# The bf16 copy of layer 1's recurrent state: from ScalarE's queue to GpSimd's

### Which function is being tuned?

```python
def step(s, inp):
    qc, kc, lfc, vc = inp
    b = jnp.cumsum(lfc, axis=1)
    q_t = qc * jnp.exp(b)
    k_t = kc * jnp.exp(-b)
    scores = jnp.where(causal, jnp.einsum('bihd,bjhd->bhij', q_t, k_t), 0.0)
    o = jnp.einsum('bhij,bjhe->bihe', scores, vc) + jnp.einsum('bihd,bhde->bihe', q_t, s)
    b_last = b[:, -1]
    s = jnp.exp(b_last)[..., None] * s + jnp.einsum('bjhd,bjhe->bhde', kc * jnp.exp(b_last[:, None] - b), vc)
    return s, o
```

### What was edited?

The copy of the state leaves ACT's step and becomes the first thing of POOL's step, with the same waits (the state's update of this step, the output matmuls of the step before) and the same signal. Nothing else is edited.

```diff
 def hg_step_act(K, seg, g, ch):
     S, L = K.S, K.L
     p, half = ch // 2, ch % 2
-    K.act.wait_ge(S["h_st"], seg, g, ch)
-    if ch > 0:
-        K.act.wait_ge(S["h_o"], seg, g, ch - 1)
-    elif g > 0:
-        K.act.wait_ge(S["h_o"], seg, 0, 15)
-    K.nc.scalar.copy(out=flat(hg_state16(K, g, ch + 1)), in_=flat(K.Shg[:, HH * g:HH * g + HH, :])).then_inc(S["h_s16"](seg, g, ch), 1)
     if half == 0 and p > 0:
         hg_sq_act(K, seg, g, p - 1)
     if half == 1 and p > 0:
@@
 def hg_step_pool(K, seg, g, ch):
+    S = K.S
     p, half = ch // 2, ch % 2
+    K.pool.wait_ge(S["h_st"], seg, g, ch)
+    if ch > 0:
+        K.pool.wait_ge(S["h_o"], seg, g, ch - 1)
+    elif g > 0:
+        K.pool.wait_ge(S["h_o"], seg, 0, 15)
+    K.nc.gpsimd.tensor_copy(out=flat(hg_state16(K, g, ch + 1)), in_=flat(K.Shg[:, HH * g:HH * g + HH, :])).then_inc(S["h_s16"](seg, g, ch), 1)
     if half == 0 and p >= 2:
         hg_out_pool(K, seg, g, p - 2)
```

### Where does the old version spend its time?

How to read it: one execution, slowest core, us unless ns; L and a number is a source line. 1 busy time by engine, 2 the same in 40 slices (tenths; PEclk the granted TensorE clock), 3 DMA queues, 4 the chain that set the end, 5 groups by cost and what they waited for, 6 DMA issues and landing times.

```text
span 2479.1 us, 33113 instructions; the slowest of 8 cores (2465.5 to 2479.1 us)
## 1 busy us (share of the span) xinstructions
PE 2013.1 (81%) x10953; PEld 1079.8 (44%) x10953; DVE 1201.8 (48%) x2424; ACT 980.8 (40%) x1881; POOL 328.0 (13%) x442
## 2 busy tenths in 40 slices
PE   2476877999897777779999486589998877689995
PEld 0243653666453356536665133234443433334442
DVE  6867444663353334446641477346622434446622
ACT  2245314662254331226530355335514545335511
POOL 4835000000010110000000005000000111100000
PEclk9887677999998675589999598689998988589997
DMA  6051553432421124334425740434323312034322
GB/s 143 18 109 50 124 117 65 76 61 42 78 52 26 35 73 111 107 72 69 69 36 93 235 77 1 90 69 76 58 49 67 66 26 35 18 67 77 60 49 90
DMA packets 118069, 175.61 MB, mean 71 GB/s; under 512 B 14720, under 2 KB 86528, under 8 KB 117120
## 3 DMA queue, kind: packets, MB, share of 16 engines
q0 software_dynamic: 27360, 105.92, 25.2%
q1 hardware_dynamic: 82096, 63.38, 9.0%
q10 hardware_dynamic: 8448, 4.20, 0.6%
HBM read 246.02 MB, written 32.76 MB: 112 GB/s over the span
## 4 chain that ended last, share of the span: by engine, by line
PE 62%; DVE 14%; ACT 10%; issue 6%; DMA 4%; POOL 3%; SPq 0%; DVEq 0%; ACTq 0%; POOLq 0%
PE ps L292 13%; PE ps L286 13%; PE ps L309 12%; PE ps L1912 5%; PE ps L1564 5%; DVE arena L225 3%; ACT arena L190 3%; PE ps L2310 2%; PE ps L753 2%; PE ps L1903 2%; DVE Shg L2221 1%; PE ps L1253 1%; PE ps L2128 1%; PE ps L2127 1%; DVE arena L795 1%
## 5 line engine op out<-in xcount | busy, mean ns | idle before, releaser
L286 PE MATMUL ps<-arena 128*128 128x384 bf16 (+2 forms) x1760 | 347.5, 348 | 11.4 <-DVE arena L225 8.7
L292 PE MATMUL ps<-arena 128*128 128x384 bf16 (+2 forms) x1760 | 335.5, 347 | 0.0
L309 PE MATMUL ps<-arena 128*128 128x384 bf16 (+2 forms) x1760 | 315.0, 342 | 0.5 <-DMA arena<-wd 0.5
L190 ACT ACTIVATE arena<-xT 128x384 bf16<-128x384 f32 (+2 forms) x200 | 90.7, 540 | 419.9 <-DVE xT L399 314.2
L286 PEld LDWEIGHTS ps<-arena 128*128 128x128 bf16 x1760 | 173.0, 98 | 171.4 <-issue 35.3
L1912 PE MATMUL ps<-arena 128*128 128x384 bf16 (+2 forms) x960 | 211.6, 378 | 33.8 <-DVE arena L1983 17.3
L292 PEld LDWEIGHTS ps<-arena 128*128 128x128 bf16 x1760 | 174.3, 99 | 147.0 <-issue 8.8
L309 PEld LDWEIGHTS ps<-arena 128*128 128x128 bf16 x1760 | 172.1, 98 | 142.7 <-issue 1.0
L374 DVE SCALAR_TENSOR_TENSOR arena<-arena,consts_sb 128x512 f32<-128x512 f32 (+2 forms) x176 | 131.9, 750 | 189.3 <-ACT arena L344 189.3
L225 DVE SCALAR_TENSOR_TENSOR arena<-xT,consts_sb,arena 128x384 bf16<-128x384 f32 (+5 forms) x200 | 135.6, 757 | 125.6 <-ACT arena L203 125.6
L399 DVE TENSOR_TENSOR xT<-xT,ps 128x384 f32<-128x384 f32 (+2 forms) x80 | 47.6, 594 | 264.2 <-PE ps L309 264.2
(11 more groups left out here) (249 smaller groups left out, 2540.7 us busy)
## 6 DMA issues: line engine op xcount, KB each, us to landing
arena<-wgu POOLq DMA_DIRECT2D x88, 512.0 KB, 5.1
arena<-wd POOLq DMA_DIRECT2D x32, 704.0 KB, 7.0
arena<-wc POOLq DMA_DIRECT2D x32, 512.0 KB, 6.9
arena<-wab POOLq DMA_DIRECT2D x20, 512.0 KB, 13.0
arena<-wo POOLq DMA_DIRECT2D x16, 512.0 KB, 6.8
arena<-hg SPq DMA_DIRECT2D x32, 256.0 KB, 3.3
hg_s<-arena SPq DMA_DIRECT2D x32, 256.0 KB, 2.5
arena<-ret SPq DMA_DIRECT2D x16, 256.0 KB, 4.3
```

Source lines behind the costliest of these rows:

```text
L190: K.nc.scalar.activation(out=K.L.sq2[ci % 2][:, k, 0:n], in_=K.xT[:, k, c0:c0 + n], func=AF.Square).then_inc(K.S["m_sq"](seg, idx, ci, k), 1)
L286: ins = nc.tensor.matmul(K.ps[ci][:, 0:n], lhsT=w[:, 0, k, :], rhs=L.hT[:, k, c0:c0 + n], start=k == 0, stop=k == KT - 1)
L292: ins = nc.tensor.matmul(K.ps[3 + ci][:, 0:n], lhsT=w[:, 1, k, :], rhs=L.hT[:, k, c0:c0 + n], start=k == 0, stop=k == KT - 1)
L309: ins = nc.tensor.matmul(K.ps[b][:, 0:n], lhsT=w[:, f, :], rhs=L.actT[:, f, c0:c0 + n], start=f == 0, stop=f == FT - 1)
```

### How long did it take before?

| | us |
|---|---|
| median of 3 runs (2483.98 to 2693.56) | 2633.59 |
| the profiled execution, its own time | 2480.64 |
| its span on the slowest core (core 3; the cores lie from 2465.5 to 2479.1) | 2479.1 |
| PE busy | 2013.1 (81%) |
| DVE busy | 1201.8 (48%) |
| ACT busy | 980.8 (40%) |
| POOL busy | 328.0 (13%) |

### What happened to the run time?

Faster: a run takes 2.4% less time than it did.

The changed kernel is faster: the ratio of its time to that of the kernel before is 0.9762, with a 95% interval from 0.9730 to 0.9794. Its profiled execution took 2422.53 us where that of before took 2480.64, 58.1 less. The medians of all runs (2508.43 after, 2558.78 before, 4 runs each) cannot be set against each other, because some executions of this program on 8 cores have one die at a lower clock, whatever the kernel; the ratio leaves those out.

The account below looks back on a forecast made before the run. Hand-overs between in-order queues, with no engine full, were taken to bound the kernel. PE idle 18.6 + 9.5, clock 13.1, less cost 1.5, made 39.7 us off the profiled 2480.64: 2441 us, range 2420 to 2640.

Parts of the forecast that it names:

- C: Second stretch of group 0's steps, interleaved with items: PE idle time forecast to shrink by 9.5 us.
- the likeliest case: Whole kernel: forecast gain of 39.7 us, to 2441 us, own range 2425 to 2458; chance 0.43.
- Within 2%: Whole kernel: time neither 2% faster (2431 us or less) nor 2% slower than before; chance 0.72.
- more than the sum: Rival, whole kernel: gains left out of the forecast add 10 us or more, giving 2430 or below; chance 0.17.
- the clock: PE's matmuls behind shortened waits, group 0's steps: full clock instead of half gives 13.1 us, bounds 0 and 13.1.
- B and D: The two stretches with group 1's steps: gain put at 0, lengths to stay as before within 2 us.
- the cost that was taken off: POOL's 0.61 us copies: five exposed hand-overs at 0.3 us each, 1.5 us in all.
- The waits of A: First stretch of group 0's steps, interleaved with items: PE's idle time forecast to shrink by 18.6 us.
- step 6: In group 0's steps: PE will wait about 2 us for DVE's L2204, replacing item V2's wait for ACT.
- Clock stays down: Rival: waits shorten but PE stays at clock 0.50 behind them, giving 2454 us; chance 0.15.
- The wait moves: Rival: group 0's later steps, held by DVE's L2204, give back gains; only 16.8 us remain, 2464; chance 0.15.
- Slower: Rival: DVE's two-input instructions block POOL's copies, taking 2.1 us or more; with all 64 on the path, 2537; chance 0.04.

### Why the prediction came out as it did

The time lay inside the range, and the sign and, for A and C, the mechanism were right, but the likeliest case was too small: 39.7 us forecast, 58.1 measured, a ratio of 0.984 against 0.9762. "Within 2%" had 0.72 and did not happen; the rival "more than the sum", with 0.17, is what happened. That the range holds says little: its lower end, 2420, lies 2.5 us below the profiled 2422.53, its upper end was set by the spread of the times and not by the mechanism, and the likeliest case's own 2425 to 2458 missed. Of the 18.4 us above the sum, 5.5 are idle time of A and C, 6.7 the clock, 4.2 B and D, 1.5 the cost that was taken off, and the rest lies outside the four stretches. Step by step:

**The waits of A.** Predicted left and measured: V0 0.3 and 0; V1 1.4 and 1.16; F2 0.5 and 0.80; step 6 about 2 and 1.99; Q1 0.7 and 0; step 8 unchanged, 4.22 and 4.29; Q2 5.8 and 5.40; Q3 0.8 and 0; G0 0.75 and 0.71. The walk was good to half a microsecond at seven of these nine places. The sum of 18.6 was too small against 22 because Q1 and Q3 left nothing and Q0's wait of 1.5 went altogether, which I had left out. V2 gave no idle time, as counted: its 2.08 before became 0.31 and the 1.99 of step 6.

**C**: 9.5 predicted, 10.5 to 11.7 measured by where the cut is made.

**The clock** was the term most mis-sized: 13.1 predicted, 19.8 measured as PE's busy time with the same matmuls (115.2 to 101.4 in A, 100.1 to 94.0 in C), outside the bounds of 0 to 13.1 that I gave it. I had counted the pieces behind the waits that went and some 2 us of steps behind them; I had not counted the next item. V2's first 16 matmuls took 5.79 us before and 3.63 after, F1's 24 took 4.95 and 3.86, with no wait in front of them in either kernel: before, their mean granted clock is 0.62 and 0.77, after 1.00 in both. The waits that had gone, 3.59 and 4.58, stood one item earlier.

**B and D** were put at 0 and gave 2.2 and 2.0. The step that failed is "ACT has 28.87 of 149.50 busy": I took idle ACT for unimportant ACT, after saying that one must not. The square (L2155) stood behind the copy there too, and PE's waits for it fall from 4.0 to 1.9 us in B and from 2.9 to 1.0 in D. Over the whole span they were 9.6 us in 6 before, and after:

```profile
PE ps L2147 <- ACT arena L2155: 5.5, 4, 1.9
...
PE ps L1903 <- ACT arena L1929: 2.6, 3, 1.2
```

The second line is the waits of all V items, 22.5 us in 5 before.

**The cost side** held. The copy takes 0.61 on POOL, as the line between two rows gave. Its exposure was put at 1.5 us and the waits for it grew by 2.1. The Trainium skill's page "SBUF — State Buffer", section "Who interferes with whom", states that a DVE instruction with at most one SBUF input, outside its 2-port modes, does not contend with GpSimd; so copies next to DVE instructions whose other operand is in PSUM should be safe. The trace agrees: no copy is longer than 0.615 us, while the cast of the keys beside L1995 (two SBUF operands) still takes 2.15 at 781.32 and 2.10 at 1969.23. In the run with the copy last in POOL's step, the four copies that met L1995 took 1.01 to 1.10, so they lost 0.4 to 0.5 us each and not the one to two of the prediction.

**The rivals.** "Clock stays down" is refuted by the 1.00 at 771.90. "The wait moves" was right in its places (steps 6 and 8 in A, three in C) and wrong in its price: step 6 in A took over V2's wait at about its length, and the others did not grow (4.22 to 4.29 in A; 5.25, 4.26 and 4.00 to 4.00, 4.26 and 4.00 in C). "Slower" needed 26 of 64 copies on the path; doubling the copy put 16 in DVE's way for 7.6 us.

What stays open: the clock's share in the gain is read from busy times, and no run kept the waits and changed the clock alone.

### What carries over to other kernels?

When an engine runs in order, ask of each of its waits what stands behind it that does not need the awaited thing; that, and not the engine's load, is the price of the wait. Try the cheapest reordering first, here a copy moved behind the item's work on its own engine, before moving work to another engine. When a wait is taken away, look at once for the next one on the same path: an edit that measured nothing alone (1.0015) was worth 2.3% after this one.

### What did the runs show of the hardware?

A GpSimd cast of 128x512 fp32 to bf16 took 0.607 to 0.615 us, no more than ScalarE's 0.617 to 0.619. I had not expected that 64 more ScalarE instructions of 0.6 us could leave the ratio where it was (0.9762 both). In the stretches read, the clock was 1.00 right behind waits of 1.16 and 1.57 us, and 0.50 or 0.51 right behind 2.08, 2.32, 4.15, 4.58, 5.40 and 5.67. The length of the wait alone does not decide it. Behind 4.07 us, in the run with the wait and no work, the eight matmuls of 512 columns took 2.95 us, between the 1.89 and 3.57 of the two levels: the clock was 0.80 in their first microsecond and 0.50 then. In Q1 after the change, behind 1.99 us, PE ran its steps at full pace first, and the mean of the stretch 798.0 to 801.5 was 0.67:

```profile
798.00:801.50 3.50, 3.50 (x17) 1.87 (x16) 0.88 (x2) 2.46 (x3) 0.93 (x3) 0.67 0.97 174
```

So what a wait costs can fall on matmuls that come some microseconds after it and have no wait of their own, as F1's did before the change.
